# Expert outputs added to the tokens by a 0/1 matrix times two fp32r parts of the gated output

**Trace summary.** One profiled execution on the slowest core, in us unless ns is written; L12 is line 12 of the kernel. 1 busy time (PEld: TensorE's weight loads), 2 busy tenths in 40 slices (PEclk: granted clock), 3 DMA queues, 4 the chain that ended last, 5 costly groups with the idle time before them and its releaser, 6 DMA issues.

```text
span 832.8 us, 11427 instructions
## 1 busy us (share of the span) xinstructions
PE 788.2 (95%) x4480; PEld 460.3 (55%) x4480; DVE 275.8 (33%) x569; ACT 214.2 (26%) x361; POOL 66.9 (8%) x99
## 2 busy tenths in 40 slices
PE   7999979999999999979999999978799999999995
PEld 2868435444344434469999997766444344434441
DVE  1525261110010101047776678876401010101013
ACT  1224041110011001145554566332210011101013
POOL 2130040000000000041221000002200000000000
PEclk9999998999999999968999999989899999999998
DMA  9954545999999999932332433059599999999941
GB/s 337 409 230 185 201 201 229 423 421 420 420 421 422 421 422 421 423 147 102 102 103 101 152 115 139 1 210 383 201 421 421 421 421 421 421 422 421 422 206 50
DMA packets 35592, 245.90 MB, mean 295 GB/s; under 512 B 4320, under 2 KB 5088, under 8 KB 7008
## 3 DMA queue, kind: packets, MB, share of 16 engines
q1 hardware_dynamic: 35552, 245.36, 72.5%
HBM read 244.29 MB, written 1.05 MB: 295 GB/s over the span
## 4 chain that ended last, share of the span: by engine, by line
PE 89%; DVE 7%; ACT 2%; issue 1%; DMA 1%; SPq 0%; DVEq 0%; ACTq 0%
PE bank L1544 27%; PE bank L1565 14%; PE bank L1572 7%; PE bank L1505 7%; PE bank L1593 4%; PE bank L1595 4%; PE bank L1591 3%; PE bank L1385 3%; PE bank L1373 2%; PE bank L1329 2%; PE bank L1731 2%; PE bank L1732 2%; PE bank L1733 2%; PE bank L1399 1%; DVE w_lo L1147 1%
## 5 line engine op out<-in xcount | busy, mean ns | idle before, releaser
L1544 PE MATMUL bank<-ring,arena 128*64 128x512 f32 x768 | 168.3, 594 | 0.0
L1544 PEld LDWEIGHTS bank<-ring,arena 128*64 128x64 f32 x768 | 54.0, 138 | 105.4 <-issue 105.4
L1565 PE MATMUL bank<-ring,arena 128*64 128x512 f32 x384 | 85.0, 595 | 0.3
L1131 DVE TENSOR_TENSOR arena<-arena,bank 128x512 f32<-128x512 f32 x16 | 11.0, 689 | 220.5 <-ACT arena L734 220.5
L1595 PE MATMUL bank<-xT_r,w_lo 128*128 128x256 f32 (+1 forms) x264 | 77.9, 295 | 0.0
L734 ACT ACTIVATE arena<-bank 128x512 f32<-128x512 f32 x16 | 9.6, 598 | 246.5 <-PE bank L1544 246.5
L1505 PEld LDWEIGHTS bank<-arena 128*128 128x128 bf16 x864 | 55.0, 103 | 15.4 <-issue 15.2
L1505 PE MATMUL bank<-arena 128*128 128x128 bf16 x864 | 59.5, 229 | 2.1 <-DVE arena L1078 2.1
L1572 PE MATMUL bank<-arena 128*128 128x512 f32 x128 | 59.3, 605 | 0.0
L1593 PE MATMUL bank<-w_hi 128*128 128x256 f32 (+1 forms) x184 | 55.7, 303 | 1.4 <-ACT xT_r L627 1.4
L1544 PE MATMUL bank<-arena 128*64 128x512 f32 x256 | 56.5, 594 | 0.0
(11 more groups left out here) (284 smaller groups left out, 1098.8 us busy)
## 6 DMA issues: line engine op xcount, KB each, us to landing
ring<-in_moe SPq DMA_DIRECT2D x144, 1024.0 KB, 13.2
arena<-in_moe SPq DMA_DIRECT2D x48, 1024.0 KB, 14.7
ring<-in_mlstm SPq DMA_DIRECT2D x24, 1024.0 KB, 4.9
ring<-in_mla_o SPq DMA_DIRECT2D x1, 4096.0 KB, 24.6
ln_gb<-in_ln SPq DMA_DIRECT2D x4, 1024.0 KB, 8.9
ring<-in_mla_ukv SPq DMA_DIRECT2D x1, 2048.0 KB, 15.4
ring<-in_mla_in SPq DMA_DIRECT2D x3, 576.0 KB, 7.7
ring<-in_mla_uq SPq DMA_DIRECT2D x1, 1536.0 KB, 11.0
```

Source lines behind the costliest of these rows:

```text
L1544: last = mm(bank[4 + m][side[e], :], E.xg[:, k, side[e]], w[:, m, e], start=(k == 0), stop=(k == DC - 1), skip_group_check=True)
L1565: last = mm(bank[5 - half][side[e], :], E.hT[:, f, side[e]], w[:, ff, e], start=(f == 0), stop=(f == FC - 1), skip_group_check=True)
```

**Starting point.**

| what | before |
|---|---|
| median of three runs | 831.79 us (831.17 to 832.16) |
| the profiled execution | 834.63 us, its span 832.8 us |
| TensorE busy in the span | 788.2 us (95%) |
| VectorE, ScalarE, GpSimd busy | 275.8, 214.2, 66.9 us |
| chain that ended last | PE 89%, DVE 7%, ACT 2%, issue 1%, DMA 1% |
| adding outputs (L1572), both stages | 128 records, 59.3 us |

**Reference program.**

```python
def grouped_moe(x, router_w, router_b, w_gate, w_up, w_down):
    ...
    w = w / jnp.sum(w, axis=-1, keepdims=True)
    gate = jnp.einsum('bsk,bske->bse', w, jax.nn.one_hot(expert_ids, N_EXPERTS, dtype=jnp.float32)).astype(x.dtype)
    y = jnp.zeros_like(x)
    for e in range(N_EXPERTS):
        h = jax.nn.silu(x @ w_gate[e]) * (x @ w_up[e])
        y = y + gate[..., e:e + 1] * (h @ w_down[e])
    return y
    ...
        x = layer_norm(DN_ALPHA * x + y, ln_g[i, 1], ln_b[i, 1])
```

**Modification.** The gates no longer stand in the matrix that adds the outputs. VectorE makes from the turned gates a matrix of zeros and ones (`one_of_slot`) and one gate per slot (`gate_of_slot`). The outputs are multiplied by the gate on their way out of PSUM and split into two fp32r parts, `ye_hi` and the rest `ye_lo`; TensorE multiplies the 0/1 matrix with both. The first half of the columns is added at the end of its pair, the second half after the up products of the next pair, and after the loop for the last one. The gate transposes move behind the up products and into bank 7, the gather is split 4 and 4 where it was 6 and 2, and in the mLSTM stage several semaphores become counts of one (not shown).

```diff
+        E.one_of_slot = rounded("one_of_slot", TC * P, arena_at + 4 * E.one_of_slot_at)[:, :].rearrange(
+            "p (t n) -> p t n", t=TC)
+        E.ye_hi = rounded("ye_hi", 2 * FF, arena_at + 4 * E.rest_b_at)[:, :].rearrange("p (a n) -> p a n", a=2)
...
                     gathered(g + 2)
+                    act.wait_ge(sem(s + "gates"), g * 2 + 2)
                     act.wait_ge(sem(s + "used"), g * PAIR_UNITS + PAIR_UNITS)
-                    nc.scalar.copy(E.ye[:, 1], bank[4][:, :]).then_inc(sem(s + "ye1"), 1)
+                    nc.scalar.activation(E.ye_half, bank[4][:, :], ACT.Copy, scale=E.gate_of_slot
+                                         ).then_inc(sem(s + "ye_half"), 1)
...
                 with dve.Fori(0, extra + PAIRS) as g:
-                    dve.wait_ge(sem(s + "gates_turned"), g + 1)
-                    V.tensor_copy(E.gt_sb, bank[6][:, 0:S].rearrange("p (t n) -> p t n", t=TC)
-                                  ).then_inc(sem(s + "gates"), 1)
-
+                    dve.wait_ge(sem(s + "ohg"), g + 1)
+                    dve.wait_ge(sem(s + "gathered"), g * 2 + 2)
                     one_hot(g + 1)
                     dve.wait_ge(sem(s + "silu"), g + 1)
                     V.tensor_tensor(E.h, E.h, bank[5][:, :], ALU.mult).then_inc(sem(s + "h"), 1)
+
+                    dve.wait_ge(sem(s + "gates_turned"), g + 1)
+                    V.tensor_scalar(E.one_of_slot, bank[7][:, 0:S].rearrange("p (t n) -> p t n", t=TC), 0.0, None,
+                                    ALU.is_gt).then_inc(sem(s + "gates"), 1)
+                    V.tensor_reduce(E.gate_of_slot, bank[7][:, 0:S], AX.X, ALU.add).then_inc(sem(s + "gates"), 1)
                     gathered(g + 2)
+
+                    dve.wait_ge(sem(s + "gates"), g * 2 + 2)
                     dve.wait_ge(sem(s + "used"), g * PAIR_UNITS + DC + 2)
-                    V.tensor_copy(E.ye[:, 0], bank[5][:, :]).then_inc(sem(s + "ye0"), 1)
+                    V.tensor_scalar(E.ye_hi[:, 0], bank[5][:, :], E.gate_of_slot, None, ALU.mult
+                                    ).then_inc(sem(s + "ye_hi"), 1)
+                    dve.wait_ge(sem(s + "ye_hi"), g * 2 + 1)
+                    V.scalar_tensor_tensor(out=E.ye_lo[:, 0], in0=bank[5][:, :], scalar=E.gate_of_slot,
+                                           in1=E.ye_hi[:, 0].bitcast(F32), op0=ALU.mult, op1=ALU.subtract
+                                           ).then_inc(sem(s + "ye0"), 1)
+                    dve.wait_ge(sem(s + "ye_half"), g + 1)
+                    V.tensor_copy(E.ye_hi[:, 1], E.ye_half).then_inc(sem(s + "ye_hi"), 1)
+                    dve.wait_ge(sem(s + "ye_hi"), g * 2 + 2)
+                    V.tensor_tensor(E.ye_lo[:, 1], E.ye_half, E.ye_hi[:, 1].bitcast(F32), ALU.subtract
+                                    ).then_inc(sem(s + "ye1"), 1)
...
+                def add_half(t, half):
+
+                    for part in (E.ye_hi, E.ye_lo):
+                        last = mm(bank[LN.moe[t][half]][:, :], E.one_of_slot[:, t], part[:, half], start=False,
+                                  stop=False, skip_group_check=True)
+                    return last
...
-                    pe.wait_ge(sem(s + "ohg"), g + 1)
                     pe.wait_ge(sem(s + "xg_by_dve"), g + 1)
-                    for t in range(TC):
-                        last = nc.tensor.transpose(bank[6][:, t * P:(t + 1) * P],
-                                                   E.ohg[:, t].rearrange("p a s -> p (a s)"), ident[:, :])
-                    last.then_inc(sem(s + "gates_turned"), 1)
-
...
+                    pe.wait_ge(sem(s + "ye1"), g + 1)
+                    for t in range(TC):
+                        add_half(t, 1)
+                    pe.wait_ge(sem(s + "ohg"), g + 1)
+                    for t in range(TC):
+                        last = nc.tensor.transpose(bank[7][:, t * P:(t + 1) * P],
+                                                   E.ohg[:, t].rearrange("p a s -> p (a s)"), ident[:, :])
+                    last.then_inc(sem(s + "gates_turned"), 1)
+
                     pe.wait_ge(sem(s + "oh"), g + 2)
-                    pe.wait_ge(sem(s + "gates"), g + 1)
-                    gather(range(0, 6))
+                    gather(range(0, 4))
                     pe.wait_ge(sem(s + "h"), g + 1)
...
-                    gather(range(6, DC))
+                    pe.wait_ge(sem(s + "gates"), g * 2 + 2)
+                    gather(range(4, DC))
                     pe.wait_ge(sem(s + "hT"), g + 1)
...
-                    for half in range(2):
-                        pe.wait_ge(sem(s + f"ye{half}"), g + 1)
-                        for t in range(TC):
-                            mm(bank[LN.moe[t][half]][:, :], E.gt_sb[:, t], E.ye[:, half], start=False, stop=False,
-                               skip_group_check=True).then_inc(sem(s + "added"), 1)
+                    pe.wait_ge(sem(s + "ye0"), g + 1)
+                    for t in range(TC):
+                        add_half(t, 0)
+                    pe.wait_ge(sem(s + "ye_half"), g + 1)
...
+                pe.wait_ge(sem(s + "ye1"), extra + (PAIRS + 1))
+                for t in range(TC):
+                    add_half(t, 1).then_inc(sem(s + "added"), 1)
```

More of the change, by code:

```diff
@@ L234, in build_trunk @@
             parts = v(3, TC, D, dt=BF16)
+            rest_b_at = v.at
             rest_b = v(TC, D)
@@ L237, in build_trunk @@
             norm = rest_a
+            one_of_slot_at = v.at
+            v(TC, P)
             sc = v(TC, EXPERTS)
@@ L259, in build_trunk @@
             ohg = v(TC, 2, SLOTS)
-            gt_sb = v(TC, P)
+            gate_of_slot = v(1)
             xg = v(DC, 2 * SLOTS)
@@ L264, in build_trunk @@
             hT = v(FC, 2 * SLOTS)
-            ye = v(2, FF)
+            ye_half = v(FF)
             assert v.at <= arena_floats - (MOE_RING - RING) * UNIT, v.at
@@ L360, in build_trunk @@
         SECOND_BY_POOL = 3
+        E.one_of_slot = rounded("one_of_slot", TC * P, arena_at + 4 * E.one_of_slot_at)[:, :].rearrange(
+            "p (t n) -> p t n", t=TC)
+        E.ye_hi = rounded("ye_hi", 2 * FF, arena_at + 4 * E.rest_b_at)[:, :].rearrange("p (a n) -> p a n", a=2)
+        E.ye_lo = rounded("ye_lo", 2 * FF, arena_at + 4 * (E.rest_b_at + 2 * FF))[:, :].rearrange(
+            "p (a n) -> p a n", a=2)
         def m_weights(i):
@@ L738, in moe @@
                     gathered(g + 2)
+                    act.wait_ge(sem(s + "gates"), g * 2 + 2)
                     act.wait_ge(sem(s + "used"), g * PAIR_UNITS + PAIR_UNITS)
-                    nc.scalar.copy(E.ye[:, 1], bank[4][:, :]).then_inc(sem(s + "ye1"), 1)
+                    nc.scalar.activation(E.ye_half, bank[4][:, :], ACT.Copy, scale=E.gate_of_slot
+                                         ).then_inc(sem(s + "ye_half"), 1)
                 own.did(nc.scalar.activation(act_stats[:, 5:6], eps[:, :], ACT.Sqrt))
-                act.wait_ge(sem(s + "added"), extra * (2 * TC) + PAIRS * 2 * TC)
+                act.wait_ge(sem(s + "added"), TC)
                 if layer == 0:
@@ L746, in moe @@
                 ys = [bank[b][:, :] for b in LN.moe[1]]
+                spent = (E.h, E.ye_half)
                 for half in range(2):
-                    own.did(nc.scalar.activation(E.ye[:, half], ys[half], ACT.Copy, scale=-1.0 / D,
+                    own.did(nc.scalar.activation(spent[half], ys[half], ACT.Copy, scale=-1.0 / D,
                                                  accum_out=act_stats[:, half:half + 1]))
@@ L755, in moe @@
                 for half in range(2):
-                    own.did(nc.scalar.activation(E.ye[:, half], ys[half], ACT.Square, bias=act_stats[:, 2:3],
+                    own.did(nc.scalar.activation(spent[half], ys[half], ACT.Square, bias=act_stats[:, 2:3],
                                                  accum_out=act_stats[:, 3 + half:4 + half]))
@@ L805, in _ @@
             z_silu(1)
-            act.wait_ge(sem("pre_ready"), 1)
+            act.wait_ge(sem("gate_rows"), 1)
             own.did(nc.scalar.activation(M.fa, M.pre[:, :, M_HEADS:], ACT.Abs))
@@ L810, in _ @@
             own.settle()
-            nc.scalar.activation(M.fa, M.fb, ACT.Ln, bias=1.0).then_inc(sem("log_ready"), 1)
+            nc.scalar.activation(M.fa, M.fb, ACT.Ln, bias=1.0).then_inc(sem("gate_logs"), 1)
             for c in range(2, 8):
                 z_silu(c)
-            act.wait_ge(sem("m_ready"), 1)
-            nc.scalar.activation(M.em, M.mt, ACT.Exp, scale=-1.0).then_inc(sem("em_ready"), 1)
+            act.wait_ge(sem("gate_rows"), 4)
+            nc.scalar.activation(M.em, M.mt, ACT.Exp, scale=-1.0).then_inc(sem("gate_logs"), 1)
             for h in range(M_HEADS):
@@ L1123, in moe @@
                 extra = extra_pairs(dve, layer)
+                own.did(V.memset(E.one_of_slot.bitcast(F32), 0.0))
+                dve.wait_ge(sem("x_part2"), (layer + 1) * TC)
+                own.did(V.memset(E.ye_hi[:, 1].bitcast(F32), 0.0))
```

(46 more changed lines are left out.)

**After the run.** Faster: a run takes 2.4% less time than it did.

The changed kernel takes 811.24 us (median of 4 executions, 810.87 to 811.91) where the kernel before takes 831.48 us beside it: a ratio of 0.9758, with a 95% interval from 0.9741 to 0.9775, or 20.2 us less by the medians.

What follows compares the result with a forecast made beforehand. TensorE was taken to bound both expert stages. Each stage gains 7 x 1.7 + 0.5, some 12.4 us, both 24.8, giving 807.2 us, range 803.5 to 813.

Steps and rivals of the forecast that it cites:

- 421 GB/s: Expert stages: the full rate at which the weights stream ahead of TensorE, at a DMA share of 1.01.
- 1.7 us less per pair in the adds: Adding a pair's outputs: eight fp32r products take 2.0 us where eight fp32 passes took 3.70 us.
- one train of 2.0 us: A pair's eight adding products: 0.23 us apart, the last 0.40 us long, so 7 x 0.23 + 0.40 = 2.0 us.
- The wait for ScalarE's scaled copy: Before the next up products: TensorE waits some 0.8 us for the copy; four adds ahead take 0.93, so little is left.
- a net gain of 0.5: Last pair of each stage: gains 0.5 us, less than the 1.7 of the other pairs.
- 3.1 us: Last pair's second half: ScalarE 0.6, two VectorE steps 0.6 to 0.7 each, two to four products; 3.1 us against 3.7.
- the 12.4 us forecast: Gain of one expert stage: 7 x 1.7 + 0.5, some 12.4 us; both stages 24.8.
- the gather's new split takes away a wait of 0.1 us: Before the down products: the gather's new split may take away a wait of about 0.1 us.
- The weights: End of the last stage: last landing near 801.6 us, last unit needed about 817.5; the change uses about 12 of 16 us.
- The way to slower: Changing fp32/fp32r or waiting for split halves costs TensorE 0.5 us at four places per pair; 837 us; slower 0.03.

**Why the prediction was right, and where it was off.**

The forecast was 807.2 us, within 803.5 to 813; measured are 811.24 us. The side and the range held, and the forecast gain of 24.6 us came in as 20.2. (The forecast's own terms add up to 24.8 us, which from 831.79 gives 807.0 us, and it wrote 421 GB/s for a row that reads 422; neither changes the outcome.) That the time lies inside the range is partly luck: several steps were off, some to one side and some to the other.

**The main cause: as fp32r the adding products take much less of TensorE's time.** The kernel before added a pair's outputs with four fp32 products, eight records 0.43 us apart, 3.54 us until the next work; the changed one does it with eight fp32r products 0.23 us apart, in 1.12 and 1.02 us. With these products put back to fp32 alone, and the whole new order kept, a pair took 28.11 us, as before the change (28.09), where fp32r gives 26.53, and the kernel took 835.78 us beside 832.71 for the kernel before. So the reordering alone gains nothing.

By the Trainium skill ("FP8 and Floating Point Precision", section "TensorE Precision Notes") true fp32 takes four passes through the array, and reduced fp32 reads the same bytes but keeps fewer bits. The trace agrees roughly: 2 x 0.43 = 0.86 us for an fp32 product, 0.23 for an fp32r one, 3.7 to 1; two fp32r parts cost about half of one fp32 product.

**The step that was mis-sized: 1.7 us less per pair in the adds; 1.40 was measured.** The forecast counted eight fp32r products as one train of 2.0 us, up to the end of its last record. They come in two groups of four, and three times in a pair TensorE goes between these products (128*128) and the up or down products (128*64). Each time costs about 0.1 us: the first product of each group is 0.33 us ahead of the second, not 0.23, and the first group's last product is 0.32 us ahead of the up products. So the groups take 1.12 and 1.02 us where four distances are 0.93. The kernel before paid this once in its adds, and once more between the gate transposes and the up products; as the transposes moved away from there, they take 0.22 us instead of 0.31. With the gather's 0.07 the pair gained 1.56 us.

The wait for ScalarE's scaled copy ahead of the up products, of which the forecast expected little to be left, costs nothing that shows. The copy takes 0.69 us, not the 0.59 of the unscaled one that the forecast put in, and the profile names it beside 0.36 us of idle time of the weight loads. But it ends at 260.92 and the up products start at 261.24, and with the second half added in its own pair, where the copy had ended 2.36 us before the up products, the group took the same 1.12 us.

**What the forecast left out: one group of adds more per stage.** The second half is added one pair later, so the first pair of a stage has nothing to add there and adds zeros, 1.03 us, and the last pair adds the second half of the pair before besides its own. From its up products to the LayerNorm the last pair takes 28.22 us, 0.24 more than before, where a net gain of 0.5 was forecast. Its own adds do better than forecast: their products were to end after 3.1 us and end 3.24 us after the first (799.34 + 0.39 - 796.49), but the LayerNorm begins at 2.81 instead of 3.74, since it now waits for the first 128 tokens alone.

Over a stage the 12.4 us forecast came in as 11.1 and 11.0: the seven distances from a pair's up products to the next gave 10.8 and 10.7 instead of 11.9, the last pair lost 0.24, and the gate transposes no longer stand ahead of the first up products, which gave 0.56. In the one pair of each stage that crosses a turn of the loop the gain was about 0.3 less: pairs there are 26.87 and 26.82 us apart instead of 26.53, where before that pair took 28.09 like most others. What costs the 0.3 was not tested.

**A step that failed on its own: the gather's new split takes away a wait of 0.1 us.** It had no term in the sum. In the changed kernel the stretch is 0.07 us shorter (3.26 against 3.33). But in the kernel before, the split 4 and 4 alone made a pair 28.19 us instead of 28.09: the wait for ScalarE's copy goes, and the turning of the hidden values begins 0.05 us after VectorE's product has ended, so that it probably waits there instead. In the changed kernel the adds and the transposes stand in front: VectorE's product ends at 250.03, and the turning starts at 251.20.

**The weights** were to allow it, barely, with 12 of 16 us used up. About 10 were, 6 are left, and TensorE waits for no weights. That the margin is real, and how thin, showed when half the adding products (those of the rest) were left out: the kernel took 804.91 us, and in each stage's last pair three units of weights arrived late, 2.49 us apart.

**The way to slower** was that changing between fp32 and fp32r, or waiting for the split halves, costs TensorE 0.5 us at four places of a pair. The trace shows about 0.1 us at three, and the format is not what costs it: with the adding products in fp32 again the two groups take 1.91 and 1.82 us where four distances are 1.72. For the split halves TensorE does not wait inside the loop, and 0.85 us once behind it.

**Why the delay belongs to it.** Splitting the second half takes ScalarE 0.69, and VectorE 0.43 and 0.69 us after the down products. With the second half added at the end of its own pair, TensorE idled 0.85 us in each pair and the kernel took 825.64 us: the delay is worth 1.17 us of the 1.56 per pair. It is worth that only with fp32r: the order alone gained nothing, fp32r without the delay 7 us of the 20 (a ratio of 0.9911).

**What stays open.** The two stages are 22.1 us shorter by the traces, the medians differ by 20.2 (18.7 to 21.5 by the interval). The profiled execution of the kernel before was 3 us above its median, and single executions of it spread over 5 us. Of the 23.6 us between the two profiled spans, 1.5 lie ahead of the first stage's gather (124.74 and 123.21 us), and from the first stage's LayerNorm to the second stage's gather, where the semaphores of the mLSTM stage changed, both take about 237 us. Where the 2 us lie was not found.

**What to carry to other kernels.**

Where TensorE bounds a stretch and multiplies fp32 by a matrix that could be zeros and ones, move the factors to the other operand on its way out of PSUM and split that in two fp32r parts: here the two parts took TensorE 60% of the time of the fp32 products, for 39 us of VectorE that TensorE waited for only at the end of each stage. The split is a chain of steps on other engines, so give it work of TensorE to hide behind; here one delayed half carried three quarters of a pair's gain. A delayed step runs once more than there are turns: here that cost 1.03 us per stage. And before shortening TensorE's turn further, see how much lead the weights have left.

**What was not expected of the hardware.**

A copy of 128x512 from PSUM on ScalarE takes 0.59 us without and 0.69 us with a scale per partition; on VectorE the copy takes 0.69 us, and the multiply by a scalar per partition with fp32r output 0.75. Going between products with 128*64 and with 128*128 weights (both on 512 columns) cost TensorE about 0.1 us each way, in fp32 and in fp32r alike (0.33 and 0.32 us instead of 0.23 for the first and last fp32r product of a group). While loads were queued the weights moved at 420 to 424 GB/s in 20 to 30 us windows, before the change and after it. By the Trainium skill ("DMA: Bandwidth & Descriptors", section "Where 436 GB/s comes from") the ports into SBUF end at 435 GB/s, and the HBM side binds transfers from HBM at about 358. The measured rate lies close to the first and above the second, so on this one core the second did not bind.
